# A router read from the residual, expert 0 gathered alone in fp32, and a ring of eight, then seven weight pairs

### Which function is being tuned?

```python
def rmsnorm(x, g):
    y = xf * lax.rsqrt(jnp.mean(xf * xf, axis=-1, keepdims=True) + RMS_EPS)
    return y * g

# layer 1, second half
h = rmsnorm(x, norm2_g[1]) * (1 + sc2) + sh2
logits = h @ router_w + router_b
top_v, top_i = lax.top_k(logits, 2)
gates = sum(one_hot(top_i, 8) * softmax(top_v))
out = sum(gates[:, e] * ((silu(h @ w1[e]) * (h @ w3[e])) @ w2[e]) for e in range(8))   # w1, w3: 1024 x 3584
x = x + g2 * out
return rmsnorm(x, final_g)
```

### Which lines change?

The router multiplies the residual `xT` by router weights that are scaled beforehand (`prepare_router`); the row's `rstd`, the shift and the bias are applied to the result. GpSimd, and no longer VectorE, scales the second token group of `hT`; the matmuls of adaLN unit 11 stand between the transposes of `hT`. `tok_hi` lies over `hT` now, and `tok` holds the tokens in fp32. Expert 0 is gathered alone from `tok`, experts 1 to 3 during expert 0 and 4 to 7 during expert 1, these as rounded part and rest. The ordering of the experts stands behind the first gather. The ring has eight places, one of them in `arena` and one split between `hg` and `raw`; the split place is given up in expert 1, the arena near the end.

```diff
+SETS = ((0, 1), (1, 4), (4, EXPERTS))
+SET_OF_NEXT = {0: 1, 1: 2}
+FIRST_PLACES = ("ffn", "arena", "raw4", "h_r", "split", "w_lo", "raw0", "raw2")
+LAST_LOAD = {"split": MOE_LOADS + 7, "arena": MOE_LOADS * EXPERTS - len(FIRST_PLACES)}
...
 at_turn["router"] = turn[0]
-pe.wait_ge(in_small, 32)
 router_bank = bank()
-def route(c):
+pe.wait_ge(router_ready, 2)
+for c in range(KT):
     for g in range(NG):
-        last = mm(router_bank[:, EXPERTS * g:EXPERTS * (g + 1)], hT[:, c, g * P:(g + 1) * P], router[:, c, :],
-                  c == 0 and g == 0, c == KT - 1, skip_group_check=True)
-    if c == KT - 1:
-        done(last)
-h_chunks(3, route)
-ada_products(1, 11)
+        mm(router_bank[:, EXPERTS * g:EXPERTS * (g + 1)], xT[:, c, g * P:(g + 1) * P], scaled_router[:, g, c, :],
+           c == 0 and g == 0, c == KT - 1, skip_group_check=True)
+done(mm(router_bank[:, 2 * EXPERTS:4 * EXPERTS], ones, small[:, 176:192], False, True, skip_group_check=True))
+h_chunks(3, ada_unit(1))
...
+            if before == 0:
+                if c % 4 == 0:
+                    pe.wait_ge(tok_copied, 4 + 2 + c // 2)
+                for g in range(NG):
+                    last = mm(ps[:, bank_of_c, 0:SLOTS], tok[:, g, c * P:(c + 1) * P], take_first[:, g, :],
+                              g == 0, g == NG - 1)
+                last.then_inc(hg_full, 1)
+                return
...
-                if t < PAIR_SLOTS // 2:
-                    sp.wait_ge(*used_up[N_SPLIT - 1])
-                elif t < PAIR_SLOTS:
+                place = PLACE_OF[t]
+                if t < len(FIRST_PLACES):
+                    if place == "arena":
+                        sp.wait_ge(mm_done, at_turn["dft_signals"])
+                    elif place in ("h_r", "w_lo"):
+                        sp.wait_ge(*used_up[N_SPLIT - 1])
+                    raw_slots = {"raw4": (4, 5), "split": (RAW - 1,), "raw0": (0, 1), "raw2": (2, 3)}.get(place, ())
                     for n in range(N_PRE - RAW, N_PRE):
-                        if n % RAW // PAIR * PAIR == (4, 0, 2)[t - PAIR_SLOTS // 2]:
+                        if n % RAW in raw_slots:
                             sp.wait_ge(*raw_free[n])
-                sp.wait_ge(e_used, PAIR * (t + 1))
-                sp.dma_start(pair_slot(t), piece).then_inc(moe_full[t % PAIR_SLOTS], 16)
-                if e and job < EXPERTS and i == PAIR_SLOTS:
+                else:
+                    sp.wait_ge(e_used, CREDIT + PAIR * (load_before(t) + 1))
+                if place == "split":
+                    for a in range(PAIR):
+                        sp.dma_start(piece_at(place, a), piece[:, a].rearrange("p b n -> p (b n)")).then_inc(
+                            moe_full[place], 16)
+                else:
+                    sp.dma_start(pair_at(place), piece).then_inc(moe_full[place], 16)
+                if e and job < EXPERTS and i == len(FIRST_PLACES) - 1:
                     store_rows(job - 1)
...
+        pool.wait_ge(coef_ready, 4)
+        for c in range(KT):
+            pool.wait_ge(h_scaled, KT * 3 + c + 1)
+            pool.tensor_scalar(hT[:, c, P:T], hT[:, c, P:T], coef[:, 3, c, 1:2], mods[:, 1, 24 + c, 1:2],
+                               ALU.mult, ALU.add).then_inc(h_part, 1)
...
+        def prepare_router():
+            dve.wait_ge(in_small, 32)
+            by_expert = router[:].rearrange("p k e -> p (k e)").rearrange("p (k e) -> p k e", e=EXPERTS)
+            for g in range(NG):
+                dve.tensor_tensor(shifted_router[:, g], by_expert,
+                                  mods[:, 1, 24:24 + KT, g:g + 1].to_broadcast([P, KT, EXPERTS]), ALU.mult)
+                last = dve.tensor_tensor(scaled_router[:, g], by_expert,
+                                         coef[:, 3, :, g:g + 1].to_broadcast([P, KT, EXPERTS]), ALU.mult)
+            last.then_inc(router_ready, 1)
+            dve.wait_ge(router_ready, 1)
+            dve.tensor_reduce(shift_sum, shifted_router.rearrange("p g k e -> p g e k"), AX_X, ALU.add).then_inc(router_ready, 1)
...
+            if r == 0:
+                for g in range(NG):
+                    act.activation(tok_hi[:, g, :], tok[:, g, :], ACT.Copy).then_inc(hi_ready, 1)
...
         def gate_values():
+            order_experts()
+            order_of_loads()
+            rest_of_tokens(0)
+            rest_of_tokens(1)
             build_take(1)
-            order_of_loads()
+            build_take(2)
             order_choices()
...
-        order_experts()
-        build_take(0)
-        rest_of_tokens(2)
-        rest_of_tokens(3)
+        for g in range(NG):
+            last = dve.tensor_scalar(take_first[:, g, :], C("slot_ids"), rank[:, g, 0:1], None, ALU.is_equal)
+        last.then_inc(take_built, 1)
         round_of(0)
```

More of the change, by code:

```diff
@@ L56, with places_in_turn @@
 RING = PAIR * PAIR_SLOTS
+FIRST_PLACES = ("ffn", "arena", "raw4", "h_r", "split", "w_lo", "raw0", "raw2")
 MOE_LOADS = MOE_PIECES // PAIR
+LAST_LOAD = {"split": MOE_LOADS + 7, "arena": MOE_LOADS * EXPERTS - len(FIRST_PLACES)}
+def places_in_turn():
+    turn, plan = list(FIRST_PLACES), []
+    for t in range(MOE_LOADS * EXPERTS * ROUNDS):
+        name = turn.pop(0)
+        while t > LAST_LOAD.get(name, t):
+            name = turn.pop(0)
+        plan.append(name)
+        turn.append(name)
+    return plan
+PLACE_OF = places_in_turn()
+LOADS_BEFORE = [PLACE_OF[:t].count(name) for t, name in enumerate(PLACE_OF)]
 STORED = EXPERTS - 1
@@ L217, in _build @@
     arena = sb("arena", [P, 8192])
-    with nc.sbuf_tensor("take", [P, BATCHES, NG, BATCH * SLOTS], F32R) as take:
+    with nc.sbuf_tensor("take", [P, NG * EXPERTS * SLOTS], F32R) as take_flat:
         pass
+    take = [take_flat[:, NG * a * SLOTS:NG * b * SLOTS].rearrange("p (g s) -> p g s", g=NG) for a, b in SETS]
     prob_pair = sb("prob_pair", [P, 2, 2 * 3 * P])
+    take_first = prob_pair[:, 0, 0:NG * SLOTS].rearrange("p (g s) -> p g s", g=NG)
     with ExitStack() as rounded:
@@ L259, in _build @@
     dft = region(DFT_N)
-    free[0] = 0
-    gate_row = region(NG, D)
-    final_row = region(D)
+    free[0] = PAIR * HALF
+    arena_2 = arena[:, 0:PAIR * HALF].rearrange("p (i n) -> p i n", i=PAIR)
     moe_silu, moe_g = region(GROUPS, QUARTER), region(GROUPS, QUARTER)
@@ L266, in _build @@
     y_slot = region(GROUPS, QUARTER)
+    final_row = arena[:, 0:D]
     x_flat = xT[:].rearrange("p k t -> p (k t)")
-    x_tok = hT[:].rearrange("p k t -> p (k t)").rearrange("p (g d) -> p g d", g=NG)
+    x_tok = tok
     hg_flat = hg[:].rearrange("p e k s -> p (e k s)")
-    taken = [[a[:, g * D:(g + 1) * D] for a in (x_flat, hg_flat)] for g in range(NG)]
+    taken = [[hg_flat[:, (NG * c + g) * D:(NG * c + g + 1) * D] for c in range(2)] for g in range(NG)]
+    gate_row = x_flat.rearrange("p (g d) -> p g d", g=NG)
     spare = raw[:, RAW - 1, :]
@@ L325, in _build @@
     sq_sum = small[:, 176:178]
+    shift_sum = small[:, 176:192].rearrange("p (g e) -> p g e", g=NG)
+    logit_bias = small[:, 208:224].rearrange("p (g e) -> p g e", g=NG)
+    scaled_router = sort_tmp[:, 0:NG * KT * EXPERTS].rearrange("p (g k e) -> p g k e", g=NG, k=KT)
+    shifted_router = sort_tmp[:, NG * KT * EXPERTS:2 * NG * KT * EXPERTS].rearrange("p (g k e) -> p g k e", g=NG, k=KT)
     ps = ctx.enter_context(nc.psum_tensor("ps", [P, 8, 512], F32))
     raw_full = [sem(f"raw_full{i}") for i in range(RAW)]
-    moe_full = [sem(f"moe_full{i}") for i in range(PAIR_SLOTS)]
+    moe_full = {name: sem(f"moe_full_{name}") for name in FIRST_PLACES}
     hi_done, lo_done = sem("hi_done"), sem("lo_done")
@@ L359, in _build @@
     chosen_ready = sem("chosen_ready")
+    router_ready = sem("router_ready")
+    hi_ready = sem("hi_ready")
     gap_ready, gap_exp_done = sem("gap_ready"), sem("gap_exp_done")
@@ L390, in groups_of, with last_load_of, load_before, pair_at @@
         return GROUPS - 1 if job in LIGHT else GROUPS
[L392 to L399, removed]
+    def last_load_of(name):
+        return max(u for u, other in enumerate(PLACE_OF) if other == name)
+    def load_before(t):
+        return max(u for u in range(t) if PLACE_OF[u] == PLACE_OF[t])
+    def pair_at(place):
+        buf, at = {"ffn": (raw_2, 2), "h_r": (raw_2, 0), "w_lo": (raw_2, 4),
+                   "arena": (arena_2, 0), "raw4": (raw, 4), "raw0": (raw, 0), "raw2": (raw, 2)}[place]
+        return buf[:, at:at + PAIR, :]
+    def piece_at(place, i):
+        if place == "split":
+            return spare if i else hg_flat[:, PAIR * HALF:(PAIR + 1) * HALF]
+        return pair_at(place)[:, i, :]
+    def landed_at(place, loads):
+        return (PAIR * 16 if place == "split" else 16) * loads
     def wide(b, rows, groups=GROUPS):
@@ L532, in ada_block, with ada_unit, step @@
             return last
-        def ada_products(l, u, between=None):
[L536 to L544, removed]
-            done(last)
+        def ada_unit(l):
+            b = bank()
+            held = []
+            def step(i):
```

(142 more changed lines are left out.)

23 lines of the change are left out of this document (7 added, 16 removed).

### Where does the old version spend its time?

The page is one execution under the profiler, slowest core; times in us unless marked ns, Lnnn a source line. Parts: engine busy times, 40 slices in busy tenths (PEclk is TensorE's granted clock), DMA queues, the critical chain, the costliest instruction groups (busy, mean ns, idle before and its releaser), DMA issues.

```text
span 1307.9 us, 39834 instructions
## 1 busy us (share of the span) xinstructions
PE 1209.9 (93%) x18864; PEld 877.4 (67%) x18864; DVE 350.5 (27%) x641; ACT 231.4 (18%) x315; POOL 36.5 (3%) x61
## 2 busy tenths in 40 slices
PE   4999999999989899999999999997789999999675
PEld 4899999999979766655566666654445666665343
DVE  3658664555454520101011101000001010010122
ACT  2434353333333300011000001000000000000001
POOL 1200100000011000000000000000000000000100
PEclk8899999999989799999999999999999999999999
DMA  9957678654465899999999999999999999999993
GB/s 381 371 200 281 269 296 329 272 194 175 180 257 228 338 356 416 406 414 426 425 424 427 424 424 425 425 426 425 427 426 424 425 423 417 411 412 420 426 425 143
DMA packets 44148, 470.65 MB, mean 360 GB/s; under 512 B 5140, under 2 KB 7736, under 8 KB 9544
## 3 DMA queue, kind: packets, MB, share of 16 engines
q1 hardware_dynamic: 42248, 462.85, 85.9%
q0 software_dynamic: 1392, 4.82, 1.0%
q10 hardware_dynamic: 336, 0.34, 0.1%
HBM read 463.92 MB, written 4.06 MB: 358 GB/s over the span
## 4 chain that ended last, share of the span: by engine, by line
PE 79%; DMA 17%; DVE 2%; issue 1%; ACT 1%; POOL 0%; SPq 0%; DVEq 0%; POOLq 0%
PE ps L505 78%; DMA raw<-moe_stream 14%; DMA raw<-dense_stream 4%; ACT w_hi L1134 0%; POOL hT L1075 0%; PE ps L685 0%; PE ps L608 0%; DVE tok L1852 0%; PE ps L927 0%; DVE w_lo L1323 0%; DVE ada_rows L1368 0%; ACT hT L1151 0%; DVE xT L1442 0%; DVE hT L1766 0%; DVE hT L1411 0%
## 5 line engine op out<-in xcount | busy, mean ns | idle before, releaser
L505 PE MATMUL ps<-raw,hg 128*32 128x256 f32 x9408 | 518.4, 379 | 32.9 <-DMA raw<-moe_stream 32.9
L505 PEld LDWEIGHTS ps<-raw,hg 128*32 128x32 f32 x9408 | 306.0, 110 | 238.0 <-DMA raw<-moe_stream 22.6
L505 PE MATMUL ps<-rnd,w_hi 128*128 128x256 f32 x1632 | 299.2, 286 | 5.5 <-DVE rnd L1423 4.2
L505 PE MATMUL ps<-raw,arena 128*32 128x256 f32 x4704 | 262.5, 381 | 21.2 <-DMA raw<-moe_stream 21.2
L505 PEld LDWEIGHTS ps<-rnd,w_hi 128*128 128x128 f32 x1632 | 256.0, 193 | 9.5 <-issue 7.5
L505 PEld LDWEIGHTS ps<-raw,arena 128*32 128x32 f32 x4704 | 155.2, 110 | 124.7 <-issue 18.5
L505 PE MATMUL ps<-rnd,w_lo 128*128 128x256 f32 x816 | 232.1, 284 | 0.0
L1779 DVE TENSOR_TENSOR arena<-ps,arena 64x768 f32<-64x768 f32 (+1 forms) x48 | 41.3, 860 | 644.2 <-ACT arena L1246 644.1
L505 PEld LDWEIGHTS ps<-rnd,w_lo 128*128 128x128 f32 x816 | 157.5, 193 | 0.0
L1246 ACT ACTIVATE arena<-ps 64x768 f32<-64x768 f32 (+1 forms) x56 | 40.5, 722 | 631.6 <-PE ps L505 631.6
L1323 DVE TENSOR_TENSOR w_lo<-raw,w_hi 128x2048 fp32r<-128x2048 f32 x53 | 121.2, 2291 | 111.6 <-ACT w_hi L1134 111.5
(11 more groups left out here) (178 smaller groups left out, 417.7 us busy)
## 6 DMA issues: line engine op xcount, KB each, us to landing
raw<-moe_stream SPq DMA_DIRECT2D x168, 2048.0 KB, 22.4
raw<-dense_stream SPq DMA_DIRECT2D x101, 1024.0 KB, 8.3
y_rows<-arena SPq DMA_DIRECT2D x20, 96.0 KB, 13.7
out<-tok SPq DMA_DIRECT2D x2, 512.0 KB, 3.3
arena<-dft_constants POOLq DMA_DIRECT2D x1, 577.0 KB, 9.2
tok<-in_x_prompt SPq DMA_DIRECT2D x1, 512.0 KB, 4.4
tok<-in_x_sample SPq DMA_DIRECT2D x1, 512.0 KB, 5.3
arena<-bias_table POOLq DMA_DIRECT2D x1, 512.0 KB, 12.7
```

The source lines that it names most:

```text
L505: return pe.matmul(out, lhsT, rhs, start=first, stop=last, **kw)
```

### How long did it take before?

| | |
|---|---|
| time, median of 3 runs | 1308.91 us (1307.12 to 1312.84) |
| profiled execution: time, span | 1309.7 us, 1307.9 us |
| PE busy | 1209.9 us (93%) |
| DVE, ACT, POOL busy | 350.5, 231.4, 36.5 us |
| DMA read from HBM | 463.92 MB, 358 GB/s over the span |
| loads of `moe_stream` | 168 of 2048 KB, 22.4 us from issue to landing (median) |

### What happened to the run time?

The kernel needs nearly the same time, 0.3% less.

The changed kernel takes 1304.97 us (median of 7 runs, 1303.61 to 1309.39) against 1308.91 us before: ratio 0.997, 95% interval 0.9959 to 0.9982. It is faster by about 4 us, a quarter of what was forecast.

A forecast was written before the change was run, and what follows sets the result against it. The weight stream was taken as the expert stage's bound, its DMA engines full at 423 GB/s. From 1308.91 us, 9.9 + 11 - 4.5 = 16.4 us of gain gave 1293 us, range 1284 to 1302.

The forecast's parts named there:

- two more places in the ring: End of expert 0: the weight stream gets two loads further ahead, 2 x 4.96 = 9.9 us gained.
- an earlier start of expert 0: Gather before expert 0: with a third of its work off, expert 0 starts near 442 us, 11 us earlier.
- a gather that moves into expert 0: During expert 0: gathering experts 1 to 3 there costs about 4.5 us, estimated from the old gather's 8.7.
- what goes ahead of the saturated stream reaches the end: Expert stage: the whole 16.4 us gain lies ahead of a saturated weight stream, so it should reach the end.
- the first standstill: Weight stream, 415 to 425 us: next place still in use; filling arena and raw pair 4 from about 412 closes it.
- The way to the other side that was feared: Last expert's row store waits behind a seventh load, GpSimd's scaling of h delays the start: 1316 us; slower 0.05.

### Why the prediction missed

The forecast was 1293 us from three terms: 9.9 us for two more places in the ring of loads, 11 us for an earlier start of expert 0, less 4.5 us for a gather that moves into expert 0. Measured were 1304.97 us, a gain of 3.9 and not 16.4 us.

| term | forecast | measured | from |
|---|---|---|---|
| two more places in the ring | +9.9 | +8.8 to +9.9 | changed kernel with six places instead of eight: 1314.88 us |
| expert 0 starts earlier | +11 | +1.5 to +3.1 | 29.2 us after the end of the dense part before; 27.7 and 26.1 after, in two traces |
| gather of experts 1 to 3 in expert 0 | -4.5 | -6.8 | 27.5 us with it, 20.7 without, in the traces |
| sum | +16.4 | +3.5 to +6.2 | time: +3.9 |

- **The step that failed is the start of expert 0, and the main cause is that unit 11's matmuls now take turns with the transposes of `hT`.** (`hT` is the scaled residual; unit 11 is a block of adaLN with weights of 32 columns, the transposes have 128.) The forecast took work off the gather, the ordering and the router, and let the stretch between the router and the gather stand as it was. But transposes and unit 11 took 5.3 us there before (3.35 + 1.96), one after the other, and take 9.7 us in turns. At each switch between the wide and the narrow weights the loading of weights stood idle, 5.3 us in all, and TensorE's granted clock stayed at 0.5 from the router until the gather was nearly done, so that the smaller gather still took 6.4 us. With the turns undone alone, unit 11 whole behind the transposes, expert 0 started 19.2 us after the dense part and the kernel took 1297.77 us, 7.2 us less. The order doesn't matter: with the unit whole ahead of the transposes the start was 19.4 us after the dense part. So the removed work was worth 10 us, near the 11, and the turns took 6.9 to 8.5 of them back.
- Behind 16 transposes or a unit of 64 matmuls in one piece the granted clock was back at 1.0, its upper level of 2.4 GHz; after 9.7 us of turns it was still at 0.5. The Trainium skill (TensorE: Matmul & The Clock Gate, Part 1) says that the throttled clock is the default state and that activity releases it. The traces agree only in part: in the turns TensorE had matmuls for all of the 9.7 us, though weights were loaded for less than half of them, and the clock was not released.
- How much of the loss is the clock and how much the switches is not settled: eight filler matmuls added among the router's, ahead of the turns, did not keep the clock up (0.60 from 430 to 450 us, 0.59 without them), so the turns were never seen at the full clock. An estimate comes from the two kernels in which unit and transposes each stand in one piece: the piece that ran first did so mostly at the lower clock, 3.3 us for the transposes (mean clock 0.55) and 3.7 us for the unit (0.60). That is 7.0 us together against 9.7 in turns, so by this estimate the switches themselves cost at most 2.7 us. The rest goes with the lower clock, for one the 2.2 us by which the gather is shorter with the turns undone (6.4 and 4.2 us).
- The gather's term was undersized: 6.8 and not 4.5 us. It was estimated from the old gather's 8.7 us for four experts, of which three quarters are already 6.5 us, and no reason for the smaller figure was given. The trace before had a nearer price: in its gather during expert 1, four short matmuls between two long groups took 0.90 us a step, 7.2 us in eight steps; here they cost 0.85 us a step (6.8 / 8). Leaving out half of its matmuls saved 2.1 us of it in the trace, and 1.6 us of time, which is within the measurement's uncertainty.
- Right were the ring's term, though agreement to a tenth of a microsecond is luck with these uncertainties, and that what goes ahead of the saturated stream reaches the end: the first standstill (415 to 425 us, 90 and 0 GB/s) became 378 and 411 GB/s, and undoing the turns took 7.2 us off the time for a start 6.9 to 8.5 us earlier. The traces bear out both: from the first transposes of the residual in the second expert to the end of the span it is 726.8 to 728.0 us in the changed kernel and its four variants with the larger ring, and 736.9 and 738.6 us with six places, in the kernel before and in the changed kernel with the smaller ring.
- The way to the other side that was feared plays no part. The chain that ended last has no row store: before and after it ends with three landings of the expert stream, the last at 1291.8 and 1291.7 us. GpSimd's scaling of `hT`, the other half of that case, ended 1.7 us before the first transpose (434.48 and 436.18 us), so it did not hold the start back.

### What carries over to other kernels?

A larger prefetch ring in front of a saturated stream was worth its places times the load here, as the stream had idle time to fill: two places of 2 MB gave 8.8 to 9.9 us. Before matmuls of one shape are woven into those of another, look for the wait that this is to hide: here TensorE waited for nothing between the transposes once they stood in one piece, and the weaving alone cost 6.9 to 8.5 us at the start of expert 0. When a start is forecast from work removed, cost every stretch that stays in between as the diff leaves it, too.

### What was not expected of the hardware?

- Turns of two transposes and one step of the unit cost 1.21 us a turn at the lower clock (0.62 + 0.59); the same transposes and unit in one piece each took 5.3 to 5.9 us together instead of 9.7.
- The granted clock fell from 1.0 to 0.5 during the router's matmuls or right behind them in all seven traces, also where eight more matmuls of 128 columns stood among the router's narrow ones.
- Halving the matmuls of a gather step took its eight steps from 6.8 to 4.7 us only.
